# Casting weight units from DRAM to DRAM ahead of tile 1, in a transformer layer kernel on eight cores

## What was changed

Units in `CAST_EARLY` (the first eight down units) are cast by a transfer from `wts` to `wtb` without passing SBUF, and tile 0 reads their copies. Units in `CAST_LATE` (sixteen up and four down units) are loaded by tile 0 as float32 and cast likewise, for tile 1 to read. GpSimd issues the casts, with at most four in flight. The other units are written back from their slots in tile 0 as before.

```diff
+CASTS_OUT = 4
...
+CAST_EARLY = tuple(U_DN + u for u in range(8))
+CAST_LATE = tuple(u for u in range(U_UP, U_DN) if u not in WRITTEN_EARLY) + tuple(U_DN + u for u in range(8, 12))
+CASTS = CAST_EARLY + CAST_LATE
 def from_input(key):
-    return key[0] <= write_back_at(key[2])
-def write_back_at(u):
-    return 1 if U_UP <= u < U_DN and u not in WRITTEN_EARLY else 0
+    return key[0] == 0 and key[2] not in CAST_EARLY
+def written_back(key):
+    return key[0] == 0 and key[2] not in CASTS
...
 def slot_free(engine, key):
-                if before[0] == write_back_at(before[2]):
+                if written_back(before):
                     engine.wait_ge(*S.at(("written", before[2])))
...
         def gpsimd_program(pool):
-            seen = [0]
+            seen, cast = [0], [0]
+            def cast_weights(n):
+                for k in range(cast[0], n):
+                    u = CASTS[k]
+                    cols = UNIT_COLS.get(u, USZ)
+                    if k >= CASTS_OUT:
+                        pool.wait_ge(*S.at(("cast_number", k - CASTS_OUT)))
+                    pool.dma_start(out=wtb_d[u, :, 0:cols], in_=wts_d[u, :, 0:cols]).then_inc(
+                        *S.dma(f"weights_cast{k % CASTS_OUT}", ("cast_number", k)))
+                    S.noted[("cast", u)] = S.noted[("cast_number", k)]
+                cast[0] = max(cast[0], n)
...
             def first_down(i):
...
                         elif tok[1] == 3 and i + 3 < NT:
                             load_x(i + 3, 0)
+                        if tok[1] > 0:
+                            cast_weights(len(CAST_EARLY) + 3 * tok[1])
...
             if NT > 1:
                 store_keys(0)
+            cast_weights(4)
+            if NT > 1:
                 loads_up_to((0, "w", U_G + 1))
...
             if NT > 1:
                 loads_up_to((1, "w", U_INA + 1))
+            cast_weights(6)
             for i in range(NT):
...
                 for jc in range(NFC):
-                    if i < 2:
-                        loads_up_to((i, "w", U_UP + jc - 1) if jc else (i + 1, "w", U_INA + 1))
+                    if i == 0:
+                        loads_up_to((0, "w", U_UP + jc - 1) if jc else (1, "w", U_INA + 1))
+                        if jc == 4:
+                            cast_weights(len(CAST_EARLY))
...
-                if i < 2:
-                    loads_up_to((i, "w", U_UP + NFC - 1))
+                if i == 0:
+                    loads_up_to((0, "w", U_UP + NFC - 1))
...
                 for s in range(4):
                     output_norm(i, s)
+                    if i == 0:
+                        cast_weights(len(CASTS) - 8 + 2 * s)
...
+                if i == 0:
+                    cast_weights(len(CASTS))
...
         def sync_program(sp):
             def load_weights(key):
...
-                    sp.wait_ge(*S.at(("written", u)))
+                    sp.wait_ge(*S.at(("cast" if u in CASTS else "written", u)))
...
             def write_back(n):
-                    if key[0] == write_back_at(key[2]):
+                    if written_back(key):
```

## The program it belongs to

```python
h = layer_norm(concat(meta, x))                    # 16 meta tokens + 4096, D_MODEL 1024
z = h @ w_in                                       # pool 512, q 384, kv 256, rope 32, gates 2048
y_pool = multiscale_pool(v_pool, ...) @ p_pool
y_mla = mla_attention(c_q, c_kv, k_rope, ...) @ p_mla   # 8 heads, block-causal chunks of 64
merged = g[0] * y_pool + g[1] * y_mla
h = layer_norm(ALPHA * h + merged @ w_out)
a = h @ w_ffn_up                                   # 1024 -> 2 * 2816
c = causal depthwise conv of width 3 over a
f = (silu(gate) * up) @ w_ffn_down                 # 2816 -> 1024
h = layer_norm(ALPHA * h + f)
return h[:, 16:]
```

## Baseline

| | before |
|---|---|
| time, median of 3 | 2338.21 us (2329.83 to 2338.88) |
| profiled execution: its own time | 2332.15 us |
| span of its slowest core (all cores) | 2330.6 us (2299.1 to 2330.6) |
| TensorE busy | 2162.9 us, 93% |
| VectorE / ScalarE / GpSimd busy | 1626.8 / 1319.5 / 632.9 us |
| mean granted TensorE clock, by core | 0.974 to 0.983 |
| HBM read / written | 366.30 / 73.92 MB |
| loads `sb_wslot<-wts` | x70, 512 KB, 10.2 us to landing |
| write-backs `wtb<-sb_wslot` | x54, 512 KB, 9.0 us to landing |
| loads `sb_wslot<-wtb` | x362, 512 KB, 4.2 us to landing |

### Its profile

How to read it: one execution, slowest core, us unless ns; L and a number is a source line. 1 busy time by engine, 2 the same in 40 slices (tenths; PEclk the granted TensorE clock), 3 DMA queues, 4 the chain that set the end, 5 groups by cost and what they waited for, 6 DMA issues and landing times.

```text
span 2330.6 us, 39316 instructions; the slowest of 8 cores (2299.1 to 2330.6 us)
## 1 busy us (share of the span) xinstructions
PE 2162.9 (93%) x10926; PEld 994.2 (43%) x10926; DVE 1626.8 (70%) x2110; ACT 1319.5 (57%) x2019; POOL 632.9 (27%) x950
## 2 busy tenths in 40 slices
PE   4589977888999999999999999999999999999796
PEld 2234433343444444444444444444444444444342
DVE  7657865666887878678757977478763797335785
ACT  3533735236652677347772678726788257994250
POOL 3112651134402541134201541025400154001141
PEclk9799989999999999999999999999999999999898
DMA  9787896859766445744557446574464744435442
GB/s 222 171 185 185 163 207 168 238 132 232 207 191 231 142 166 159 229 172 155 170 160 240 147 152 197 150 241 140 165 182 116 241 141 141 115 106 184 151 152 93
DMA packets 132925, 404.46 MB, mean 174 GB/s; under 512 B 15676, under 2 KB 22972, under 8 KB 132684
## 3 DMA queue, kind: packets, MB, share of 16 engines
q1 hardware_dynamic: 98288, 283.69, 39.1%
q0 software_dynamic: 30944, 111.23, 19.7%
q10 hardware_dynamic: 3488, 7.04, 1.1%
HBM read 366.30 MB, written 73.92 MB: 189 GB/s over the span
## 4 chain that ended last, share of the span: by engine, by line
PE 78%; DMA 10%; DVE 5%; issue 3%; POOL 1%; ACT 1%; DVEq 0%; ACTq 0%; SPq 0%; POOLq 0%
PE ps L668 24%; PE ps L399 19%; PE ps L569 9%; PE ps L590 9%; PE ps L688 9%; PE ps L641 5%; DMA sb_wslot<-wtb 4%; DMA sb_wslot<-wts 3%; DMA wtb<-sb_wslot 1%; PE ps L411 1%; DVE sb_cn L1163 1%; DMA res<-sb_xr 1%; DVE sb_htm L1011 1%; PE ps L501 1%; ACT sb_pt L853 0%
## 5 line engine op out<-in xcount | busy, mean ns | idle before, releaser
L853 ACT ACTIVATE sb_pt<-ps 128x1024 bf16<-128x1024 f32 x576 | 573.7, 1000 | 175.8 <-PE ps L569 161.6
L668 PE MATMUL ps<-sb_hTh,sb_wslot 128*128 128x512 bf16 x2816 | 632.6, 380 | 12.2 <-DMA sb_wslot<-wts 8.5
L688 PE MATMUL ps<-sb_wslot,sb_arena 128*128 128x512 bf16 x1408 | 466.5, 382 | 25.5 <-DMA sb_wslot<-wts 23.1
L668 PEld LDWEIGHTS ps<-sb_hTh,sb_wslot 128*128 128x128 bf16 x2816 | 274.1, 98 | 345.5 <-issue 23.0
L399 PE MATMUL ps<-sb_hTx,sb_wslot 128*128 128x512 bf16 (+1 forms) x1664 | 388.9, 382 | 6.4 <-DMA sb_wslot<-wtb 5.5
L1236 DVE SCALAR_TENSOR_TENSOR sb_cc<-ps,sb_consts,sb_cc 128x511 f32<-128x511 f32 x352 | 263.0, 747 | 93.0 <-ACT sb_cc L894 77.1
L894 ACT ACTIVATE sb_cc<-ps,sb_consts 128x512 f32<-128x512 f32 x352 | 273.2, 777 | 70.0 <-PE ps L668 62.9
L1472 POOL TENSOR_TENSOR sb_arena<-sb_cc 128x512 bf16<-128x512 f32 x176 | 227.0, 1290 | 305.2 <-ACT sb_cc L902 305.2
L569 PE MATMUL ps<-sb_qa,sb_kslot 96*128 96x512 bf16 x896 | 298.8, 381 | 4.6 <-ACT sb_pt L853 4.1
L590 PE MATMUL ps<-sb_pt,sb_kslot 128*128 128x512 bf16 x896 | 293.6, 378 | 0.0
L1239 DVE SCALAR_TENSOR_TENSOR sb_cc<-ps,sb_consts,sb_cc 128x510 f32<-128x510 f32 x352 | 263.3, 748 | 36.6
(11 more groups left out here) (166 smaller groups left out, 2344.1 us busy)
## 6 DMA issues: line engine op xcount, KB each, us to landing
sb_wslot<-wtb SPq DMA_DIRECT2D x362, 512.0 KB, 4.2
sb_wslot<-wts POOLq DMA_DIRECT2D x70, 512.0 KB, 10.2
wtb<-sb_wslot SPq DMA_DIRECT2D x54, 512.0 KB, 9.0
sb_kslot<-kvv SPq DMA_DIRECT2D x96, 256.0 KB, 4.8
sb_kslot<-kvk SPq DMA_DIRECT2D x96, 192.0 KB, 3.6
out<-sb_htm POOLq DMA_DIRECT2D x32, 512.0 KB, 5.3
res<-sb_xr POOLq DMA_DIRECT2D x28, 512.0 KB, 4.9
sb_htm<-res POOLq DMA_DIRECT2D x28, 512.0 KB, 7.3
```

The costliest lines, as they stand in the source:

```text
L668: ins = pe.matmul(ps[b][:, :], lhsT=wu[:, kc * 256 + br * 128:kc * 256 + (br + 1) * 128], rhs=hTh[:, kc * T:(kc + 1) * T], start=kc == 0, ...
L688: ins = pe.matmul(ps[b][:, :], lhsT=arena[:, kc * T + s * 128:kc * T + (s + 1) * 128], rhs=wd[kc // 4][:, (kc % 4) * 512:(kc % 4 + 1) * 51 ...
L853: act.activation(out=pt[k % NP][:, 0:W], in_=ps2[1 + k % 2][:, 0:W], func=AF.Exp, scale=ATTN_SCALE).then_inc(*S.up("act_exped", ("p", j, k)))
```

## Timing with the edit

Change in run time: +2.2%.

| | before | after |
|---|---|---|
| time, median | 2338.55 us | 2410.72 us |
| ratio of the times, 95% interval | | 1.0217 [1.0162, 1.0273] |
| profiled execution: its own time | 2332.15 us | 2392.89 us |
| span of its slowest core (all cores) | 2330.6 us (2299.1 to 2330.6) | 2391.3 us (2365.3 to 2391.3) |
| HBM read / written | 366.30 / 73.92 MB | 382.29 / 73.92 MB |

The kernel became slower by 2.2%, about 51 us.

What follows compares the result with a forecast made beforehand. TensorE was taken to bound the kernel nearly everywhere; 2338.2 us less 37 (19 and 10 of waits, 8 of clock) plus 15 (13 of waiting, 2 for early casts) gave 2316 us, between 2298 and 2340.

Steps and rivals of the forecast that it cites:

- TensorE bounds the kernel, so only idle time and clock in tiles 0 and 1 are at stake: Whole kernel: TensorE bounds it nearly everywhere; only its idle time and clock in tiles 0 and 1 can be won.
- Some 19 of the 23.1 us that the down matmuls wait for float32 weights go: Tile 0's down stage: eight units arrive as bfloat16 copies, removing some 19 of 23.1 us of waits for `wts`.
- where transfers leave room: Tile 0's down stage, 350 to 410 us: nine late casts run there, with no waiting counted for them.
- The early casts cost 2 us: Before tile 0's up stage: the early casts fill gaps and add 2 us.
- Tile 1's up stage gains 10 us of waits, and clock: Tile 1's up stage: 8.5 us of waits and a few on `wtb` go, 10 us; clock counted separately.
- 8 us of clock come back: Tile 0's down and tile 1's up stage: of 14 us lost to the clock, less idling returns 8.
- The casts add 13 us of waiting in tile 1's front: From about 410 us: eleven casts, some 36 us of engine time, add 13 us to the present 14.2 of waiting.
- The way to the other side: Tile 1: eleven casts delay weight loads, stores and residual loads; 45 us added against 37 won, 2347 us; slower 0.15.
- the 37 us won: Tiles 0 and 1: the sum removed, from 19 us of down waits, 10 of tile 1 waits and 8 of clock.

## Review

### Why the prediction was wrong

The main cause of the outcome, stated outright: eleven of the twenty late casts (the units in `CAST_LATE`) were issued just where tile 1's front needs its transfers, and lengthened that stage by 48 of the 57.6 us that it grew (91.4 to 149.0 us in the median core); without these eleven it took 100.6 us, and the kernel was 0.55% slower than before instead of 2.2%. They did it in two ways that hide each other. Tile 0's output stores and tile 1's residual loads stood behind casts on GpSimd's queue and landed in 25.5 and 29.5 us; with the eleven casts issued behind them it was 5.0 and 8.4. And the weight loads on SyncE's queue took turns with the casts' packets of 32 KB. With only the packets made small (4 KB) the stage took 144.5 us. With only the eleven casts moved behind the residual loads it took 134.6 (148.0 without the move, in a kernel otherwise the same). With both it took 100.9, and 15 us were paid later, in the up stage.

Point by point:

- *TensorE bounds the kernel, so only idle time and clock in tiles 0 and 1 are at stake.* Right: all that follows tile 1 took 1638.7 us before and 1636.5 after.
- *Some 19 of the 23.1 us that the down matmuls wait for float32 weights go.* Right for the early casts by themselves: with these alone the wait was 2.2 us and the stage 74.3 us instead of 95.3. In the change it was lost again: the nine other late casts, issued in that stage, took 19 us back (93.8 us). One wait of 18.2 us was for float32 loads issued at 356.62 us, right behind three casts issued at 355.13 us on the same queue. The forecast had these nine run "where transfers leave room", at no cost.
- *The early casts cost 2 us.* They cost 9 to 10 us in tile 0's up stage, where the DMA engines were busy 0.89 of the time already; with the late casts alone the stage was back at 95.3 us. That is half of the 21 us that they gain in the down stage. With the early casts alone the median core was 7 us faster (2307.6 against 2314.6 us, nine executions each), and the kernel, timed by its slowest core, took 0.9999 of the time before.
- *Tile 1's up stage gains 10 us of waits, and clock.* Right in kind: 93.5 to 84.8 us, at a granted clock of 1.00 on the slowest core (0.94 before), with TensorE busy throughout.
- *8 us of clock come back.* Only in that up stage. Tile 0's down stage stayed at a granted clock of 0.87, and tile 1's front, which idled more, fell to 0.79 from 0.96; its matmuls were busy for 92.8 us instead of 86.9.
- *The casts add 13 us of waiting in tile 1's front.* This is the step that failed: the front grew by 57.6 us. The forecast priced a cast by the engine time of a float32 load, 3.3 us (measured: 4.05 us on the slowest core), and set eleven of them, 36 us, against a stage whose DMA engines are 0.61 busy. A busy share says how much engine time is free, and not what a transfer issued behind a cast must wait for. The "present" wait of 14.2 us, to which the 13 were added, is moreover that of 0 to 900 us; in the front it was 7.6 us, and became 36.7, beside 14.7 us of waits for the residual that was loaded behind the casts.
- *The way to the other side: the eleven casts delay the weight loads, the stores and the residual loads, 45 us added against 37 won, 2347 us* (by these terms 2346). This is what happened, though the forecast gave slower a chance of 0.15 only. Its price was too low, and the 37 us won did not come: the stages that gained, tile 0's down stage and tile 1's up stage, gave 10 us together. Nor was it GpSimd's waiting in order for the cast four back, which it named as the means: with none of these waits the kernel still took 1.0229 of the time before.

On the packets: while the casts had GpSimd's queue to themselves, it and SyncE's queue sent 247 and 248 packets in 38 us, and with 4 KB packets 851 and 850; the weights got 0.90 and 3.10 MB through. The Trainium skill, *DMA: Bandwidth & Descriptors*, section "Queues, rings and completion order", says that each engine takes the queues with work in turn and changes only at the end of a packet. The traces agree: equal counts of packets, whatever their size.

What stays open: why 15 us of the eleven casts remain with both edits. The DMA engines were then busy 0.86 of the front, which speaks for plain engine time, but that was not isolated. Leaving out the eleven casts also brought back the float32 loads and write-backs of seven up units in tile 1 and the write-backs of four down units in tile 0, so the 48 us compare the casts with that way, and not with no work at all. Nor were the rows of `wtb` set apart, which made the packets small, tried on the kernel before; that this costs nothing by itself is read only from the later tiles (1633.9 us with it, 1636.5 without).

### What to carry to other kernels

Idle DMA time is not a free place for bulk copies: look at what is issued behind them on the same queue, and at what shares the engines packet by packet. Issue a bulk copy behind the loads and stores that something waits for, and look at its packets: the contiguous casts here went in packets of 32 KB beside weight loads in packets of 4 KB, and rows set apart at the destination made them 4 KB too. When undoing one suspected cause changes nothing but its own landings, undo it together with the next suspect before you drop it.

### What the runs showed of the hardware

- A cast of 512 KB (at the destination) from DRAM to DRAM, contiguous on both sides, went as sixteen packets of 32,768 bytes, one on each DMA engine, with a mean of 4.05 us (3.72 to 3.94 us on the other seven cores). With rows of 4 KB set apart at the destination it went in packets of 4,096 bytes.
- The larger packet brought no speed for the kernel: with small ones the front was 4.5 us shorter and tile 0's down stage 7.3 us, though the slowest core's time stayed the same (1.0235 against 1.0217).
- GpSimd's and SyncE's queues shared the engines packet for packet: 247 to 248 with casts in packets of 32 KB, 851 to 850 with casts in packets of 4 KB. A packet of 4 bytes counted as one.
- What is issued behind casts on GpSimd's queue lands late: two stores took 22 and 29 us there, and the median store 5.0 us when the casts were issued behind it. Weight loads on the other queue were slowed too, from 7.0 to 21.9 us, and to 14.3 with small packets.
